# Seven of the third layer's eighteen projection tiles moved, in pieces, into that layer's attention

**Profile.** One profiled execution on the slowest core, in us unless ns is written; L12 is line 12 of the kernel. 1 busy time (PEld: TensorE's weight loads), 2 busy tenths in 40 slices (PEclk: granted clock), 3 DMA queues, 4 the chain that ended last, 5 costly groups with the idle time before them and its releaser, 6 DMA issues.

```text
span 3561.4 us, 47397 instructions
## 1 busy us (share of the span) xinstructions
PE 3385.8 (95%) x18907; PEld 2755.0 (77%) x18907; DVE 2033.4 (57%) x3206; ACT 1310.7 (37%) x1974; POOL 426.7 (12%) x387
## 2 busy tenths in 40 slices
PE   7998999999999889999999889999999999999998
PEld 5776788888877667887887567888888866578886
DVE  3766456535557655868534756663555555564355
ACT  4346332212224454323233544321222545444233
POOL 2004450000000040000002541000000023200000
PEclk9999999999999999999999999999999999999999
DMA  5440133333322103546321112342432211123332
GB/s 188 139 136 13 43 59 120 131 99 126 125 62 72 48 2 107 189 160 202 105 58 42 25 37 61 110 138 90 130 128 68 57 36 32 32 77 99 96 100 73
DMA packets 477242, 321.87 MB, mean 90 GB/s; under 512 B 54872, under 2 KB 450558, under 8 KB 477024
## 3 DMA queue, kind: packets, MB, share of 16 engines
q1 hardware_dynamic: 467104, 304.13, 28.0%
q0 software_dynamic: 9920, 14.71, 1.6%
HBM read 313.20 MB, written 3.57 MB: 89 GB/s over the span
## 4 chain that ended last, share of the span: by engine, by line
PE 83%; DVE 8%; ACT 4%; issue 3%; DMA 1%; POOL 0%; SPq 0%; DVEq 0%; ACTq 0%; POOLq 0%
PE PS L1077 79%; PE PS L1389 3%; DVE CPROD L2707 2%; DVE TMP L2470 1%; DVE HL L2454 1%; DVE TMP L3008 1%; ACT BIG L1906 1%; DVE ATT L2541 1%; DMA RAW<-in_w_in 1%; ACT TMP L1832 1%; ACT SPH L1697 0%; DMA XSTG<-in_x 0%; ACT HH L1835 0%; ACT PTR L1884 0%; DVE CACC L2786 0%
## 5 line engine op out<-in xcount | busy, mean ns | idle before, releaser
L1077 PE MATMUL PS<-HH,SPH 128*128 128x512 f32 (+1 forms) x3424 | 1171.6, 355 | 32.5 <-ACT HH L1835 11.9
L1077 PE MATMUL PS<-HL,SPH 128*128 128x512 f32 (+1 forms) x3424 | 1132.8, 354 | 7.7 <-DVE HL L2454 7.4
L1077 PEld LDWEIGHTS PS<-HH,SPH 128*128 128x128 f32 x3424 | 650.0, 190 | 146.5 <-issue 34.2
L1077 PE MATMUL PS<-HH,SPL 128*128 128x512 f32 (+1 forms) x3424 | 737.0, 355 | 0.0
L1077 PEld LDWEIGHTS PS<-HL,SPH 128*128 128x128 f32 x3424 | 641.7, 190 | 101.6 <-DVE HL L2454 15.5
L2302 DVE TENSOR_TENSOR SPL<-RAW,SPH 128x1024 fp32r<-128x1024 f32 (+3 forms) x367 | 458.2, 1249 | 370.1 <-ACT SPH L1697 369.9
L1077 PEld LDWEIGHTS PS<-HH,SPL 128*128 128x128 f32 x3424 | 578.0, 190 | 97.8 <-issue 7.2
L1697 ACT ACTIVATE SPH<-RAW 128x1024 fp32r<-128x1024 f32 (+3 forms) x367 | 393.2, 1071 | 574.8 <-PE PS L1077 499.9
L1077 PE MATMUL PS<-MH,SPH 128*128 128x512 f32 (+1 forms) x1056 | 361.4, 355 | 0.8 <-ACT SPH L1697 0.8
L1077 PE MATMUL PS<-ML,SPH 128*128 128x512 f32 (+1 forms) x1056 | 358.6, 354 | 0.0
L2642 DVE SCALAR_TENSOR_TENSOR X<-PS,MOD,X 128x512 f32<-128x512 f32 (+1 forms) x144 | 95.3, 661 | 370.9 <-PE PS L1077 369.1
(11 more groups left out here) (339 smaller groups left out, 3555.3 us busy)
## 6 DMA issues: line engine op xcount, KB each, us to landing
MS<-in_mod_turned SPq DMA_DIRECT2D x144, 512.0 KB, 5.3
RAW<-in_l_w_up SPq DMA_DIRECT2D x88, 512.0 KB, 3.9
RAW<-in_w_gate SPq DMA_DIRECT2D x44, 512.0 KB, 4.2
RAW<-in_w_val SPq DMA_DIRECT2D x44, 512.0 KB, 4.2
RAW<-in_w_down SPq DMA_DIRECT2D x32, 704.0 KB, 4.8
RAW<-in_l_w_down SPq DMA_DIRECT2D x32, 704.0 KB, 4.7
RAW<-in_w_in SPq DMA_DIRECT2D x40, 512.0 KB, 4.4
MS<-in_w_mod SPq DMA_DIRECT2D x32, 512.0 KB, 4.7
```

The source lines that it names most:

```text
L1077: return pe.matmul(o, a, b, start=start, stop=stop)
```

**Starting point.**

| What | Value |
|---|---|
| median of 3 runs | 3565.73 us (3562.67 to 3569.79) |
| profiled execution, own time | 3563.23 us |
| its span | 3561.4 us |
| TensorE (PE) busy | 3385.8 us, 95% |
| VectorE (DVE) busy | 2033.4 us, 57% |
| ScalarE (ACT) busy | 1310.7 us, 37% |
| GpSimd (POOL) busy | 426.7 us, 12% |
| mean granted clock | 0.992 |

**Computes.**

```python
def _even_mixer(h, hc, w_in, q_gain, k_gain, rpb, w_out, need_ctx):
    b, length, _ = h.shape
    cos, sin = _axial_rope(length, HEAD_DIM, h.dtype)

    def project(t):
        qa, ka, va, qb, kb, vb = jnp.split(t @ w_in, EVEN_SPLITS, axis=-1)
        return (_rms_norm(_heads(qa, A_HEADS_2, HEAD_DIM), q_gain),
                _rms_norm(_heads(ka, A_KV_HEADS, HEAD_DIM), k_gain),
                _heads(va, A_KV_HEADS, HEAD_DIM),
                _heads(qb, B_HEADS_2, HEAD_DIM), _heads(kb, B_HEADS_2, HEAD_DIM), _heads(vb, B_HEADS_2, HEAD_DIM))

    qa, ka, va, qb, kb, vb = project(h)
    qac, kac, vac, qbc, kbc, vbc = project(hc)
    qa = _rope(qa, cos, sin)
    ka = _rope(ka, cos, sin)
    ya = _dense_attention(qa.reshape(b, A_KV_HEADS, A_GROUP, length, HEAD_DIM), ka, va, kac, vac,
                          HEAD_SCALE).reshape(b, A_HEADS_2, length, HEAD_DIM)
    yb = _neighbourhood_attention(qb, kb, vb, kbc, vbc, rpb, HEAD_SCALE)
    y = _merge_heads(jnp.concatenate([ya, yb], axis=1)) @ w_out
    yc = None
    if need_ctx:
        lc = hc.shape[1]
        yac = _context_attention(qac.reshape(b, A_KV_HEADS, A_GROUP, lc, HEAD_DIM), kac, vac,
                                 HEAD_SCALE).reshape(b, A_HEADS_2, lc, HEAD_DIM)
        ybc = _context_attention(qbc[:, :, None], kbc, vbc, HEAD_SCALE)[:, :, 0]
        yc = _merge_heads(jnp.concatenate([yac, ybc], axis=1)) @ w_out
    return y, yc
```

**Change tried.** The third layer's projection computes 11 tiles ahead of the attention, in the order 5, 4, 0, 1, 2, 3, 14 to 17, 10. The other seven (6, 11, 7, 12, 8, 13, 9) are cut in four pieces of 8 to 16 matmuls each, 28 pieces on the steps 0 to 31, all into the PSUM tile `STAT`; a piece stands on TensorE behind the scores and ahead of the turns of the step. ScalarE reads each finished tile out. The clock-keeping matmuls of steps with a piece are gone. The block outputs go by ScalarE alone to `BIG`, and the split into `HH` and `HL` follows chunk by chunk (`mix_natural`). The scaling of `X` stands beside the projection tiles, buffers of the weights lie in gaps of the slab buffers, `w_out` starts with its two first tiles together, and the bias loads wait on other steps. The diff, cut:

```diff
-                    order = [5, 14, 15, 16, 17, 4, 0, 1, 2, 3, 10, 11, 12, 13, 6, 7, 8, 9]
+                    order = [5, 4, 0, 1, 2, 3, 14, 15, 16, 17, 10]
                     L["order"] = order
-                    L["w_in"] = add("w_in", d["l0_w_in_2"], DC, [m * P for m in order], [TOK] * 18)
+                    L["w_in"] = add("w_in", d["l0_w_in_2"], DC, [m * P for m in order], [TOK] * len(order))
+                    L["late_chunks"] = [6, 11, 7, 12, 8, 13, 9]
+                    L["late"] = [add("late", d["l0_w_in_2"], DC, [m * P], [TOK]) for m in L["late_chunks"]]
...
+            for x in [L["w_in"], L["ffn"][0][0]] + ([L["w_out"]] if blk == 0 or l == 0 else []):
...
+        GAPS = [place(f"GAP{i}", [P, TOK], F32, o + 4 * DC * P) for i, o in enumerate((raw0, sph0, spl0))]
...
-        QK_CHUNKS, QK_AT, VALUES_AT = (4, 0, 1, 2, 3), 6, {2: (0, 1), 3: (2,), 4: (3,), 5: (4,)}
+        QK_CHUNKS, QK_AT, VALUES_AT = (4, 0, 1, 2, 3), 2, {7: (0, 1), 8: (2,), 9: (3,), 10: (4,)}
+
+        PIECES = 4
+
+        MIX_AT = {33: 0, 34: 1, 35: 2, 36: 3, 37: 4, 38: 5, 40: 6}
...
-                slots = ["T0", "T1", 5, "H4", "H5", "H6"]
+                slots = ["T0", "T1", "G0", "G1", 5, "G2"]
...
+                slots = ["T0", "T1", "G0", "G1", "T2", "G2"]
                 for p in range(4):
                     for seq in seqs:
                         add_group("plain" if seq[0] else "near", seq if seq[0] else (0, LAT, 0, 4), pair=p,
-                                  slots=[0, 1] + ([5 + p, 9 + p] if p else ["H7", "L7"]) + ["T0", "T1", "T2", 5],
+                                  slots=slots,
                                   maps=[(big(6 + p), big(10 + p), halves[e]) for e in range(2)],
-                                  v=[lambda j, c=64 * (2 * p + e): VTB[:, j, c:c + 64] for e in range(2)], rows=halves, dst=4 + p)
+                                  v=[lambda j, c=64 * (2 * p + e): VTB[:, j, c:c + 64] for e in range(2)], rows=halves, dst=6 + p)
...
+                self.pieces = {}
+                if "late" in L:
+                    pieces = [(x, c, i) for x, c in zip(L["late"], L["late_chunks"]) for i in range(PIECES)]
+                    self.pieces = {33 * i // len(pieces): piece for i, piece in enumerate(pieces)}
...
-                        rr.insert(2 if self.mla else len(rr), ("o", True, not self.diff, dict(step=c)))
+                        rr.insert(2 if self.mla else len(rr), ("o", True, self.mla, dict(step=c)))
...
-                sp.wait_ge(S.s_done, A.side(near[0], 1) + 1)
-                load_bias(1)
+                for e, n in enumerate((near[0], near[3])):
+                    sp.wait_ge(S.s_done, A.side(n, 1) + 1)
+                    load_bias(1, [e])
...
+                        if li == 2 and x is L["late"][0]:
+                            sp.wait_ge(S.bias_made, 16 * 109)
+                            load_bias(0)
+                        if x is L["w_out"] and li == 2 and j == 1:
                             load_biases(L["attention"])
...
+            def piece(x, i):
+
+                t, slot = x.t0, x.t0 % 2
+                if i == 0:
+                    pe.wait_ge(S.hi_ready, t + 1)
+                    pe.wait_ge(S.tile_free, t)
+                if i == 2:
+                    pe.wait_ge(S.lo_ready, t + 1)
+                for a, n, hi, ks in (((0, LAT, True, range(0, 5)),), ((0, LAT, True, range(5, 8)), (LAT, CTX, True, range(0, 4))),
+                                     ((LAT, CTX, True, range(4, 8)), (LAT, CTX, False, range(8))), ((0, LAT, False, range(8)),))[i]:
+                    for k in ks:
+                        if hi:
+                            mm(STAT[:, a:a + n], chunk_of(SPH, slot, DC, k), HH[:, k, a:a + n], k == 0, False)
+                            mm(STAT[:, a:a + n], chunk_of(SPH, slot, DC, k), HL[:, k, a:a + n], False, False)
+                        else:
+                            last = mm(STAT[:, a:a + n], chunk_of(SPL, slot, DC, k), HH[:, k, a:a + n], False, k == DC - 1)
+                if i == PIECES - 1:
+                    last.then_inc(S.tile_done, 1)
...
+                    if G["kind"] == "near" and part == 0 and blocks[0] == 0:
+                        pe.wait_ge(S.tile_free, max(x.t0 for x, c in zip(L["late"], L["late_chunks"]) if (c - 6) % 4 == G["pair"]) + 1)
...
+                    if n in A.pieces:
+                        x, c, i = A.pieces[n]
+                        piece(x, i)
...
-                    if n < 3:
+                    if n < 3 and n not in A.pieces:
...
+            def mix_natural(c):
+
+                parts = by_columns(HH[:, c, :], c + 2) if c >= 4 else [(slice(0, TOK), HH[:, c, :])]
+                for cols, dst in parts:
+                    last = act.activation(dst, shaped(big(c + 2 if c >= 4 else c)[:, cols], dst), ACT.Copy)
+                last.then_inc(S.mix_hi, w.one(S.mix_hi))
...
+                def read_piece(n):
+
+                    x, c, i = A.pieces[n]
+                    if i == 0:
+                        split_next(x.t0)
+                    if i == PIECES - 1:
+                        act.wait_ge(S.tile_done, x.t0 + 1)
+                        for cols, src in by_columns(STAT[:, 0:TOK], c):
+                            dst = big(c)[:, cols]
+                            last = act.activation(shaped(dst, src), src, ACT.Copy, scale=0.125 if c >= 10 else 1.0)
+                        last.then_inc(S.tile_free, 1)
+                        if lead_next.get(x.t0 + 1):
+                            split_next(x.t0 + 1)
...
+                        if j >= 2 and j - 2 < DC:
+                            act.activation(X[:, j - 2, 0:T], X[:, j - 2, 0:T], ACT.Copy, scale=DEEPNORM_ALPHA)\
+                                .then_inc(S.alpha_done, w.one(S.alpha_done))
...
-                if li == 2:
-
-                    for c in range(DC):
-                        act.wait_ge(*w.last)
-                        act.activation(X[:, c, 0:T], X[:, c, 0:T], ACT.Copy, scale=DEEPNORM_ALPHA)\
-                            .then_inc(S.alpha_done, w.one(S.alpha_done))
...
+            def mix_natural(c):
+
+                dve.wait_ge(S.mix_hi, w.seen(S.mix_hi))
+                his = by_columns(HH[:, c, :], c + 2) if c >= 4 else [(slice(0, TOK), HH[:, c, :])]
+                los = by_columns(HL[:, c, :], c + 2) if c >= 4 else [(slice(0, TOK), HL[:, c, :])]
+                for (cols, lo), (_, hi) in zip(los, his):
+                    last = dve.tensor_tensor(lo, shaped(big(c + 2 if c >= 4 else c)[:, cols], lo), hi.bitcast(F32), ALU.subtract)
+                last.then_inc(S.mix_ready, w.one(S.mix_ready))
+
...
-                    if n:
-                        read_outs(n - 1)
...
+                    if n in A.pieces:
+                        x, c, i = A.pieces[n]
+                        if i == 0:
+                            split(x.t0 + 1, (x.t0 + 1) % 2, kc_of[x.t0 + 1])
+                        if i == PIECES - 1 and lead_next.get(x.t0 + 1):
+                            split(x.t0 + 2, x.t0 % 2, kc_of[x.t0 + 2])
+                    if A.pieces and n in MIX_AT:
+                        mix_natural(MIX_AT[n])
```

More of the change, by code:

```diff
@@ L153, in build @@
                 L["ffn"].append((up, dn))
-            for x in [L["w_in"], L["ffn"][0][0]] + ([L["w_out"]] if blk == 0 else []):
+            for x in [L["w_in"], L["ffn"][0][0]] + ([L["w_out"]] if blk == 0 or l == 0 else []):
                 x.lead = 2
@@ L191, in build, with chunks_of, chunk_of @@
         CKL = place("CKL", [P, 2, TOK], F32R, big0 + 12 * LAT * 4 + 2 * TOK * 4)
+        raw0 = at[0]
         RAW = [place(f"RAW{i}", [P, KMAX, P]) for i in range(2)]
+        sph0 = at[0]
         SPH = [place(f"SPH{i}", [P, KMAX, P], F32R) for i in range(2)]
+        spl0 = at[0]
         SPL = [place(f"SPL{i}", [P, KMAX, P], F32R) for i in range(2)]
+        GAPS = [place(f"GAP{i}", [P, TOK], F32, o + 4 * DC * P) for i, o in enumerate((raw0, sph0, spl0))]
+        assert 2 * (KMAX - DC) * P == TOK and sph0 - raw0 == 8 * KMAX * P
+        def chunks_of(buffers, slot, kc):
+            k0 = KMAX - kc if slot else 0
+            return buffers[slot][:, k0:k0 + kc, :]
+        def chunk_of(buffers, slot, kc, k):
+            return buffers[slot][:, (KMAX - kc if slot else 0) + k, :]
         pt0 = at[0]
@@ L237, in build @@
         assert 8 * CONVW <= 6272 and 6272 + 512 * 11 <= 4 * TOK * 4
-        BIAS = [[place(f"BIAS{r}{i}", [P, 4 * NEAR], F32, at0 + i * 16 * NEAR) for i in range(2)]
-                for r, at0 in enumerate((e0, big0 + 2 * TOK * 4))]
+        BIAS = [[place(f"BIAS{r}{i}", [P, 4 * NEAR], F32, o) for i, o in enumerate(places)]
+                for r, places in enumerate(((e0, e0 + 16 * NEAR), (big0 + 4 * TOK * 4, pt0 + 4 * LAT * 4)))]
         PTR = place("PTR", [P, 2 * NTC, LAT], F32, pt0)
@@ L598, in near_values @@
             return u + k if u < 3 else 3 * k
-        QK_CHUNKS, QK_AT, VALUES_AT = (4, 0, 1, 2, 3), 6, {2: (0, 1), 3: (2,), 4: (3,), 5: (4,)}
```

(82 more changed lines are left out.)

2 lines of the change are left out of this document (removed).

**Outcome.** New time over old: 1.0129, so slower.

The changed kernel took 3610.71 us (median of 4 runs, 3609.14 to 3617.75) against 3564.2 us before (median of 4, taken beside it): 1.0129 times, interval 1.0115 to 1.0144, or 46.5 us slower. 3550 us had been forecast.

A forecast was written before the change was run, and what follows sets the result against it. TensorE was taken to bound the kernel where the change acts. Filled waits 19, clock-keeping matmuls 2, hand-overs -6 and scaling 1 summed to 16 us less, giving 3550 us, range 3537 to 3563 us.

The forecast's parts named there:

- TensorE bounds this part, and seven tiles are 57.5 us: Ahead of the attention TensorE is busy all 25 us of a stretch; moving seven tiles takes 57.5 us away there.
- No other engine is full, so the waits can be filled: In the attention VectorE is busy about 19 of 25 us, ScalarE about 15 at most; TensorE waits on short chains.
- All tiles share one PSUM tile, which costs six hand-overs, 6 us: Moved tiles in the attention: six hand-overs wait for ScalarE's read, some 1 us each, 6 us added.
- The attention runs at full granted clock: Inside the attention TensorE is busy 21 to 22 (dense) or 18 to 19 (neighbourhood) of 25 us, at full clock.
- The strongest way to the other side: delayed scores delay the exponentials, 3576 us: Attention waits reappear, hand-overs cost 2 us each: 12 us added, 2 saved, about 3576 us; slower by over 0.2%: chance 0.08.
- Bias tables and the query and key chain: In the attention, tables asked for two steps ahead, or the chain with 5 tiles behind it, not 8, may come late.
- Three quarters of 25 idle us are filled, 19 us: Pieces fill three quarters of about 14 us idle in dense steps and 11 in neighbourhood steps: 19 us gained.
- the 16 us of the whole sum: Whole kernel: the forecast gain, 19 + 2 - 6 + 1 = 16 us less.
- The added splits and copies fit in, and the earlier scaling of the residual gives 1 us: Added splits and copies fit into VectorE and ScalarE; scaling the residual earlier gains 1 us by estimate.
- the 2 us for the clock-keeping matmuls: Clock-keeping matmuls that the change removes are worth about 2 us by estimate.

**Why the prediction was wrong.**

The change moved seven projection tiles, in 28 pieces, into the third layer's attention. The forecast was 16 us faster; it was 46.5 us slower (3610.71 against 3564.2 us). The main cause is the PSUM tile in which the pieces add up, together with the order of ScalarE's work. The tile had been the third of those in which the scores go round. With two, the scores of a step need the second exponential of the step before, and ScalarE made that one only behind the copies of the turns. The kernel before with two score tiles and nothing else of the change took 3653.3 us, 88.9 us more; pieces and the rest gave 42.6 us back.

Point by point:

- *TensorE bounds this part, and seven tiles are 57.5 us.* Right in size. The attention starts 59 us earlier.
- *No other engine is full, so the waits can be filled.* In part right. The two largest waits ahead of the turns fell from 12.3 and 7.4 us to 0.7 and 1.6 us (with two score tiles and no pieces they were 9.8 and 5.5 us). But an idle engine says nothing of how many steps of work may be under way: that is set by buffers, and the change took one.
- *All tiles share one PSUM tile, which costs six hand-overs, 6 us.* This is the step that failed. The prediction priced the tile for the pieces that use it (6 us; the trace has 2.1 us of waits for ScalarE's reads of the pieces) and put the scores that lost it at nothing. What it cost is 39 waits at the scores, 61.9 us in all, 1.6 us each: turns, the copy of the turns (0.4 to 0.7 us), the second exponential (0.9 us), then the scores.
- *The attention runs at full granted clock.* That was so before and did not hold after the change. The mean granted clock over the attention fell from 1.00 to 0.96, which is about 8 us; with two tiles and no pieces it fell to 0.84, and the same TensorE instructions took 190.3 us and not 151.3.
- *The strongest way to the other side: delayed scores delay the exponentials, 3576 us.* The loop was the right one, but its direction and size were not: the late exponentials delay the scores. Bias tables and the query and key chain came in time: no wait for either stands among the waits of VectorE, which adds the bias, or of TensorE in that stretch.
- *Three quarters of 25 idle us are filled, 19 us.* The dense steps and the twelve neighbourhood steps with pieces were counted as 100 and 45 us and took 93.4 and 53.8 us before, which moves the 19 us by about 1 us. With three tiles the filling could not be run for the dense half. The nearest run, with both exponentials first and three buffers for the neighbourhood scores, took 3555.64 us, 9.4 us faster than before (ratio 0.9962 to 0.9981), so some gain of the forecast's kind is there, about 60% of the 16 us of the whole sum. Where two tiles leave more idle time the pieces and the rest of the change give more: 42.6 us, and 41.1 us with the exponentials first.
- *The added splits and copies fit in, and the earlier scaling of the residual gives 1 us.* As a whole this did not hold. From the first maximum of the last attention step to the end, the four kernels with the change take 1472.9 to 1474.5 us and the four without it 1463.5 to 1465.4 us: some 10 us lost. A wait of 3.4 us behind the first two tiles of `w_out`, which now start together, for the additions to the residual, and a granted clock of 0.86 in the 25 us around it, are part of that; which step of the change brings it was not run alone. Nor do the 1 us for the scaling and the 2 us for the clock-keeping matmuls stand in any run.

That it is the tile through ScalarE's order, and not the pieces' place, is shown by four runs. The changed kernel with both exponentials ahead of the turn copies took 3563.98 us, 46.7 us less, with pieces and tiles left alone. With three buffers for the neighbourhood half alone it took 3580.08 us, and the twelve steps from 20 to 32 went from 85.0 to 65.5 us while the dense steps stayed at 147.1. The same reordering in the kernel before, with its three tiles, cost 20.6 us, and with two tiles and no pieces it won back 48.2 of the 88.9 us: the old order was the right one for three tiles and the wrong one for two. The 40.7 us that stay without pieces are the part of the two tiles that this order does not mend.

The Trainium skill, Perfetto Trace Analysis, section Optimizing Tensor Performance, says that independent groups of matmuls should rotate through different PSUM banks, so that reading one out overlaps the next group. This case's runs agree in direction: with one tile less in the rotation, and the order of the reads as it was, the kernel took 88.9 us more.

**What to carry to other kernels.**

Before work is moved into the waits of a pipeline, ask which buffer it will live in and who has it now; count, for each producer, which instruction of the consumer frees its next buffer, with the old number of buffers and with the new. When a ring gets shorter, the consumer's order has to be looked at again: what frees the ring goes first. Work that fills waits cannot be priced from idle shares alone; 57.5 us of moved work filled 8.5 us of idle time net in the best of these kernels, of 34.7 us that were there.

**What the runs showed of the hardware.**

With one wait in each step at the scores, most of them 1.5 to 2.4 us, and no pieces, TensorE's granted clock was at its lower level in places. Two stretches of the kernel before with two score tiles alone. The columns are the stretch, its length, the busy time of TensorE, its weight loads, VectorE, ScalarE and GpSimd, then the mean granted clock as a share of 2.4 GHz (a mean between the levels of 1.2 and 2.4 GHz), and the share and GB/s of DMA:

```profile
1925.00:1950.00 25.00, 17.69 (x92) 11.37 (x88) 13.12 (x25) 9.80 (x27) 10.43 (x4) 0.81 0.00 1
...
2075.00:2100.00 25.00, 17.97 (x110) 11.61 (x106) 11.95 (x43) 8.51 (x25) 11.29 (x8) 0.76 0.19 42
```

TensorE's busy time over that attention rose by 39 us (151.3 to 190.3) with the same instructions, so about 44% of the 88.9 us is the clock and not the wait itself. By estimate, a mean of 0.84 over its 274 us is 0.16 x 274 = 44 us of clock lost, most of it under busy time. The waits alone do not settle it: in the changed kernel, with 39 such waits and a piece in most steps, the clock stayed at 1.00 through the dense steps from 1875 to 2000 us, and its mean over the attention was 0.96. A busy time that grows without more instructions is the sign to look for. The Trainium skill, TensorE: Matmul & The Clock Gate, section on PSUM-queue depth-cycling, tells of a kernel in which short idle times between groups of matmuls, as it cycles through PSUM banks, make the clock swing; the mean clock of 0.84 here agrees.
